# Moving low-part subtractions from GpSimd to VectorE, and reordering convolution taps, in a two-layer decoder step

## The diff under test

It has three parts. In `modulate`, the prompt's low parts `ulo` of blocks 4 to 7 are subtracted by VectorE, behind its own four, and no longer by GpSimd. In the FFN's first tile, the samples' columns are modulated in two halves of four blocks, the high product is one matmul of 320 columns per block, which waits for its half, and VectorE subtracts all eight `xlo` blocks instead of six. In the convolution, VectorE does six prompt taps fewer before the first sample's maximum (three instead of four behind each of four blocks, then 22 instead of 24) and they fall to `taps(4 * CW)` behind that maximum; GpSimd does the low part of block g2_2 before its last three sample taps and no longer behind them.

```diff
--- before.py
+++ after.py
@@ -434,7 +434,7 @@
                             nc.tensor.matmul(o, wlx[:, n % RING, k * P:(k + 1) * P], uhi[:, k, :], start=False, stop=False)
                         pe.wait_ge(*at("dve_ul", "samples"))
                         for k in range(KC):
-                            pe.wait_ge(*at("dve_ul" if k < KC // 2 else "pool_ul", k))
+                            pe.wait_ge(*at("dve_ul", k))
                             last = nc.tensor.matmul(o, hi[:, k * P:(k + 1) * P], ulo[:, k, :], start=False, stop=k == KC - 1)
                         last.then_inc(*ev("pe_z", name))
 
@@ -942,16 +942,13 @@
                     def first_tile(o, hi, lo, name):
 
                         for k in range(KC):
-                            pe.wait_ge(*at("act_x", k))
-                            nc.tensor.matmul(o[:, 0:SEQ], hi[:, k * P:(k + 1) * P], xhi[:, k, 0:SEQ], start=k == 0, stop=False)
-                        pe.wait_ge(*at("act_x", "samples"))
-                        for k in range(KC):
-                            nc.tensor.matmul(o[:, SAMP], hi[:, k * P:(k + 1) * P], xhi[:, k, SAMP], start=False, stop=False)
+                            pe.wait_ge(*at("act_x", ("samples", k // 4)))
+                            nc.tensor.matmul(o, hi[:, k * P:(k + 1) * P], xhi[:, k, :], start=k == 0, stop=False)
                         pe.wait_ge(*at("pool_w", "first"))
                         for k in range(KC):
                             nc.tensor.matmul(o, lo[:, k * P:(k + 1) * P], xhi[:, k, :], start=False, stop=False)
                         for k in range(KC):
-                            pe.wait_ge(*at("dve_x" if k < 6 else "pool_xl", k))
+                            pe.wait_ge(*at("dve_x", k))
                             last = nc.tensor.matmul(o, hi[:, k * P:(k + 1) * P], xlo[:, k, :], start=False, stop=k == KC - 1)
                         last.then_inc(*ev("pe_z", name))
 
@@ -1489,12 +1486,14 @@
                     ada(20, 22)
                     squares(1)
                     ada(22, 24)
-                    for k in range(KC):
-                        act.wait_ge(*at("dve_r", ("xn", 1, k)))
-                        nc.scalar.activation(xhi[:, k, 0:SEQ], x[:, k, 0:SEQ], ACT.Identity, bias=mod[:, 24 + k, 0:1],
-                                             scale=mod[:, 32 + k, 0:1]).then_inc(*ev("act_x", k))
-                    act.wait_ge(*at("dve_u2", "s2"))
-                    go("act_x", "samples", xhi[:, :, SAMP], acc[:, :, SAMP], ACT.Copy)
+                    for half in range(2):
+                        ks = slice(4 * half, 4 * half + 4)
+                        for k in range(4 * half, 4 * half + 4):
+                            act.wait_ge(*at("dve_r", ("xn", 1, k)))
+                            nc.scalar.activation(xhi[:, k, 0:SEQ], x[:, k, 0:SEQ], ACT.Identity, bias=mod[:, 24 + k, 0:1],
+                                                 scale=mod[:, 32 + k, 0:1]).then_inc(*ev("act_x", k))
+                        act.wait_ge(*at("dve_u2", ("s2", half)))
+                        go("act_x", ("samples", half), xhi[:, ks, SAMP], acc[:, ks, SAMP], ACT.Copy)
                     for j in range(FT):
                         split(j + 1)
                         if j >= 2:
@@ -1569,14 +1568,16 @@
                         V().tensor_tensor(ds, ds, per_batch(sh), ALU.add).then_inc(*ev("dve_u", "s2"))
 
                         def prompt(k):
-                            return mps[k][:, 0:SEQ]
+                            return mps[k][:, 0:SEQ] if k < KC // 2 else acc[:, k, 0:SEQ]
                         for k in range(KC // 2):
                             V().tensor_scalar(prompt(k), x[:, k, 0:SEQ], sc[:, k, 0:1], sh[:, k, 0:1], ALU.mult, ALU.add).then_inc(*ev("dve_u", ("p", k)))
                         if C.layer:
                             dve.wait_ge(*times("out_y", 32, C.layer - 1))
                         dve.wait_ge(*at("act_uh", "samples"))
                         V().tensor_tensor(ulo[:, :, SAMP], samples, uhi[:, :, SAMP], ALU.subtract).then_inc(*ev("dve_ul", "samples"))
-                        for k in range(KC // 2):
+                        for k in range(KC):
+                            if k >= KC // 2:
+                                dve.wait_ge(*at("pool_u", k))
                             dve.wait_ge(*at("act_uh", k))
                             V().tensor_tensor(ulo[:, k, 0:SEQ], prompt(k), uhi[:, k, 0:SEQ], ALU.subtract).then_inc(*ev("dve_ul", k))
 
@@ -1966,8 +1967,8 @@
                     state_update("d", P, 6)
                     head_gate("d", 3, 1, 2)
                     state_update("d", P, 7)
-                    gated(3, 0, behind=4)
-                    taps(24)
+                    gated(3, 0, behind=3)
+                    taps(22)
                     gated(3, 4, behind=4)
 
                     def conv_center():
@@ -2104,18 +2105,20 @@
                     V().tensor_tensor(sh, sh, shifted, ALU.add).then_inc(*ev("dve_u2", "sh"))
                     V().scalar_tensor_tensor(out=sc, in0=sc, scalar=1.0, in1=nine("ln1g"), op0=ALU.add, op1=ALU.mult).then_inc(*ev("dve_u2", "sc"))
                     rstd = deviation(1)
+                    for half in range(2):
+                        ks = slice(4 * half, 4 * half + 4)
+                        for k in range(4 * half, 4 * half + 4):
+                            nc.vector.tensor_tensor(x[:, k, :], u[:, k, :], rstd, ALU.mult).then_inc(*ev("dve_r", ("xn", 1, k)))
+                        xs, ds = (v[:, ks, SAMP].rearrange("p k (b t) -> p k b t", b=NB) for v in (x, acc))
+                        sc_, sh_ = (v[:, ks, 1:9].rearrange("p k (b t) -> p k b t", t=1).to_broadcast([P, 4, NB, TS]) for v in (sc, sh))
+                        dve.wait_ge(*at("dve_r", ("xn", 1, 4 * half + 3)))
+                        dve.wait_ge(*at("pe_m", ("var", 1)))
+                        V().tensor_tensor(ds, xs, sc_, ALU.mult).then_inc(*ev("dve_u2", ("s1", half)))
+                        dve.wait_ge(*at("dve_u2", ("s1", half)))
+                        V().tensor_tensor(ds, ds, sh_, ALU.add).then_inc(*ev("dve_u2", ("s2", half)))
                     for k in range(KC):
-                        nc.vector.tensor_tensor(x[:, k, :], u[:, k, :], rstd, ALU.mult).then_inc(*ev("dve_r", ("xn", 1, k)))
-                    xs, ds = (v[:, :, SAMP].rearrange("p k (b t) -> p k b t", b=NB) for v in (x, acc))
-                    sc_, sh_ = (v[:, :, 1:9].rearrange("p k (b t) -> p k b t", t=1).to_broadcast([P, KC, NB, TS]) for v in (sc, sh))
-                    dve.wait_ge(*at("dve_r", ("xn", 1, KC - 1)))
-                    dve.wait_ge(*at("pe_m", ("var", 1)))
-                    V().tensor_tensor(ds, xs, sc_, ALU.mult).then_inc(*ev("dve_u2", "s1"))
-                    dve.wait_ge(*at("dve_u2", "s1"))
-                    V().tensor_tensor(ds, ds, sh_, ALU.add).then_inc(*ev("dve_u2", "s2"))
-                    dve.wait_ge(*at("act_x", "samples"))
-                    for k in range(6):
                         dve.wait_ge(*at("pool_x", k))
+                        dve.wait_ge(*at("act_x", ("samples", k // 4)))
                         V().tensor_tensor(xlo[:, k, :], acc[:, k, :], xhi[:, k, :], ALU.subtract).then_inc(*ev("dve_x", k))
                     for j in range(FT):
                         split(j + 1)
@@ -2167,11 +2170,6 @@
                     pool.wait_ge(*at("dve_u", "sc"))
                     for k in range(KC // 2, KC):
                         G().tensor_scalar(acc[:, k, 0:SEQ], x[:, k, 0:SEQ], mod[:, KC + k, 0:1], mod[:, k, 0:1], ALU.mult, ALU.add).then_inc(*ev("pool_u", k))
-                    if C.layer:
-                        pool.wait_ge(*times("out_y", 32, C.layer - 1))
-                    for k in range(KC // 2, KC):
-                        pool.wait_ge(*at("act_uh", k))
-                        G().tensor_tensor(ulo[:, k, 0:SEQ], acc[:, k, 0:SEQ], uhi[:, k, 0:SEQ], ALU.subtract).then_inc(*ev("pool_ul", k))
                     if C.layer == 0:
                         low_of("small", 1)
                         pool.wait_ge(pre["pre_const"], 16)
@@ -2252,8 +2250,9 @@
                         if i < 3:
                             low_of(f"{name[:3]}{int(name[3]) + 2}")
                             conv_taps(9 + 5 * i, 14 + 5 * i)
-                    conv_taps(24, CW)
+                    conv_taps(24, 28)
                     low_of("g2_2")
+                    conv_taps(28, CW)
                     for q in range(SPLIT.index(("in", "g2_4", "g2_5")), len(SPLIT)):
                         low(q)
 
@@ -2265,9 +2264,6 @@
                                 pool.wait_ge(*at("dve_r", ("xn", 1, k)))
                                 G().tensor_scalar(acc[:, k, 0:SEQ], x[:, k, 0:SEQ], mod[:, 32 + k, 0:1], mod[:, 24 + k, 0:1], ALU.mult,
                                                 ALU.add).then_inc(*ev("pool_x", k))
-                            pool.wait_ge(*at("act_x", "samples"))
```

(2 more changed lines are left out.)

## What the kernel has to compute

```python
def trunk_layer(x, c, pos, lw, st, mla_past):
    mod = jax.nn.silu(c) @ lw['w_ada'] + lw['b_ada']
    sh1, sc1, g1, sh2, sc2, g2 = jnp.split(mod[:, None, :], 6, axis=-1)
    u = x * (1.0 + sc1) + sh1
    mix, new_st = mixer_branches(u, pos, lw, st, mla_past)
    x = layer_norm(DEEPNORM_ALPHA * x + g1 * mix, lw['ln1_g'], lw['ln1_b'])
    u2 = x * (1.0 + sc2) + sh2
    f = (jax.nn.silu(u2 @ lw['w1']) * (u2 @ lw['w3'])) @ lw['w2']
    x = layer_norm(DEEPNORM_ALPHA * x + g2 * f, lw['ln2_g'], lw['ln2_b'])
    return x, new_st
```

## Baseline

| what | value |
|---|---|
| device time, median of 3 | 1797.04 us (1794.95 to 1798.19) |
| profiled execution: its time, its span | 1794.95 us, 1793.0 us |
| TensorE busy | 1695.0 us, 95% |
| VectorE, ScalarE, GpSimd busy | 810.3 us, 733.4 us, 718.5 us |
| mean granted TensorE clock | 0.978 |
| one low half of a weight block on GpSimd (L2151) | 2381 ns mean |
| one prompt tap on VectorE (L1909) | 481 ns median; 4 in a row take 1.65 us |
| one sample tap on GpSimd (L2234, L2241) | 0.62 to 0.65 and 0.72 to 0.74 us |
| one `xlo` block on VectorE (L2119) | 497 ns least, 2464 ns most |

### Its profile

How to read it: one execution, slowest core, us unless ns; L and a number is a source line. 1 busy time by engine, 2 the same in 40 slices (tenths; PEclk the granted TensorE clock), 3 DMA queues, 4 the chain that set the end, 5 groups by cost and what they waited for, 6 DMA issues and landing times. The chain is left out here.

```text
span 1793.0 us, 29773 instructions
## 1 busy us (share of the span) xinstructions
PE 1695.0 (95%) x11010; PEld 1467.3 (82%) x11010; DVE 810.3 (45%) x1865; ACT 733.4 (41%) x1107; POOL 718.5 (40%) x458
## 2 busy tenths in 40 slices
PE   4999999999999989999979989999999999999997
PEld 2887889887668869998867879898866678899996
DVE  2464276656431353332255534865753323533323
ACT  2455634333534244442344554442354332444422
POOL 1444556646113433333333445655551234433331
PEclk8999999999999989999999999999999999999999
DMA  8365335437675344445624553352576744444440
GB/s 355 112 250 188 106 113 176 136 107 271 224 280 183 118 181 149 150 159 199 212 104 186 198 192 88 126 199 84 171 261 241 274 144 167 142 141 153 153 142 30
DMA packets 73521, 307.67 MB, mean 172 GB/s; under 512 B 15842, under 2 KB 25506, under 8 KB 43426
## 3 DMA queue, kind: packets, MB, share of 16 engines
q1 hardware_dynamic: 73378, 305.77, 48.8%
HBM read 291.81 MB, written 13.94 MB: 171 GB/s over the span
## 5 line engine op out<-in xcount | busy, mean ns | idle before, releaser
L2151 POOL TENSOR_TENSOR wlx<-ring,wh 128x1024 fp32r<-128x1024 f32 x172 | 409.6, 2381 | 635.9 <-ACT wh L1171 628.3
L454 PE MATMUL zps<-uhi,wh 128*128 128x320 f32 x1232 | 382.9, 323 | 2.3 <-DVE qabs L1635 1.7
L455 PE MATMUL zps<-ulo,wh 128*128 128x320 f32 x1232 | 368.8, 312 | 0.0
L1171 ACT ACTIVATE wh<-ring 128x1024 fp32r<-128x1024 f32 x172 | 182.2, 1060 | 356.4 <-PE zps L455 220.1
L2272 POOL TENSOR_TENSOR wlo<-ring,whi 128x1024 fp32r<-128x1024 f32 x66 | 160.3, 2429 | 307.7 <-ACT whi L1134 307.2
L454 PEld LDWEIGHTS zps<-uhi,wh 128*128 128x128 f32 x1232 | 235.3, 191 | 16.0 <-issue 7.7
L455 PEld LDWEIGHTS zps<-ulo,wh 128*128 128x128 f32 x1232 | 235.5, 191 | 0.9
L938 PE MATMUL zps<-xhi,whi 128*128 128x320 f32 x688 | 212.8, 309 | 0.0
L940 PE MATMUL zps<-xhi,wlo 128*128 128x320 f32 x688 | 212.6, 309 | 0.0
L939 PE MATMUL zps<-xlo,whi 128*128 128x320 f32 x688 | 212.6, 309 | 0.0
L459 PE MATMUL zps<-uhi,wlx 128*128 128x320 f32 x1232 | 206.2, 309 | 0.0
(11 more groups left out here) (288 smaller groups left out, 2520.3 us busy)
## 6 DMA issues: line engine op xcount, KB each, us to landing
ring<-wpack_dram SPq DMA_DIRECT2D x222, 1024.0 KB, 4.9
arena<-cache_dram SPq DMA_DIRECT2D x128, 320.0 KB, 4.8
arena<-stateA_dram SPq DMA_DIRECT2D x2, 2064.0 KB, 9.6
o_cn_s<-arena SPq DMA_DIRECT2D x2, 2064.0 KB, 11.8
arena<-stateD_dram SPq DMA_DIRECT2D x2, 2048.0 KB, 11.7
o_ret_s<-arena SPq DMA_DIRECT2D x2, 2048.0 KB, 11.0
x<-x_dram SPq DMA_DIRECT2D x2, 1280.0 KB, 9.6
o_y<-x SPq DMA_DIRECT2D x4, 640.0 KB, 3.0
```

The costliest lines, as they stand in the source:

```text
L454: nc.tensor.matmul(o, hi[:, k * P:(k + 1) * P], xh[:, k, :], start=k == 0, stop=False)
L455: last = nc.tensor.matmul(o, hi[:, k * P:(k + 1) * P], xl[:, k, :], start=False, stop=False)
L1171: nc.scalar.activation(wh[:, i, :], ring[:, g % RING, i * 1024:(i + 1) * 1024], ACT.Copy).then_inc(*ev("act_hq", (q, i), layer=layer))
L2151: G().tensor_tensor(low_ring(SPLIT[q])[:, half], ring_of(SPLIT[q])[:, half], wh[:, i, :], ALU.subtract).then_inc(*ev("pool_l", (q, i)))
```

## Measured

New time over old: 1.0066, so slower.

The changed kernel took 1809.41 us (median, 1806.05 to 1810.36) against 1797.0 us: a ratio of 1.0066, 95% interval 1.0045 to 1.0089, so it is slower by some 12 us (8 to 16).

The account below looks back on a forecast made before the run. The prediction took TensorE (95% busy) to bound the kernel, so only its waits count. Its terms, -2.4 + 5.4 + 2.5 - 1.4 = +4.1 us on 1797.0, gave 1801.1 us, range 1796.0 to 1804.8 us.

Parts of the forecast that it names:

- A new wait of 2.7 us per layer at the channel sum: Convolution: GpSimd's three sample taps behind g2_2's low part end near 450.0, TensorE wants the last at 447.36; +5.4 us.
- Six prompt taps moved behind the first maximum save the waits of 1.06 and 1.35 us: Convolution: maximum starts 2.4 us earlier, so both TensorE waits before its first sample transpose go; -2.4 us.
- The opening tile costs about 2 us in layer 0 and 0.5 us in layer 1: Opening tile: a VectorE low part waits out GpSimd's weight subtraction in layer 0, no such meeting in layer 1; +2.5 us.
- The first FFN tile gains 0.7 us per layer: First FFN tile: last xlo ready near 657.2 instead of 657.6, one matmul left instead of three; -1.4 us in all.

## Afterwards

### Why the prediction was wrong in size, and where it was right

The forecast was 1801.1 us (1796.0 to 1804.8), 4.1 us slower, with the larger part of it at the convolution's channel sum; measured were 1809.4 us, 12 us slower. The direction and the main place were right, the size was not.

The main cause: GpSimd makes the low part of the weight block g2_2 before its last three sample taps. The low part has to wait for ScalarE's high part, so the taps end 4.2 us behind it, and TensorE waits 2.6 us for the last tap at the channel sum in each layer. In five of six such waits its clock then fell to the lower level. On one chip the changed kernel was 15.1 us slower than the kernel before (10.9 to 19.4), and with only this order put back 5.4 us slower (2.9 to 8.1); the order alone, in the kernel before, cost 8.4 us (5.4 to 11.5). One run does not fit so well: on another chip the changed kernel with the order put back was 9.0 us slower (5.7 to 12.4). The order's share of the whole is therefore known as the largest, about two thirds, and no closer.

Step by step:

- *A new wait of 2.7 us per layer at the channel sum.* The wait is right: 2.62 and 2.63 us. This is the term that failed most in size, since only the wait was counted: +5.4 us were entered, and in the profiled execution it cost 9.8 us. The stretch around it, from the second sample's maximum to the third's, grew by 5.45 and 4.30 us: in layer 0 the channel sum behind the wait ran 4.63 us instead of 2.42 us at a granted clock of 0.50 of full speed, and the next tile began at that clock. With two taps behind the low part instead of three, in the kernel before, the waits were 1.25 us, the channel sum took its 2.42 us at full clock, and the kernel took +0.4 us (-2.0 to 2.9). Of the Trainium skill, the page "TensorE: Matmul & The Clock Gate", section "What's actually happening", says that the clock has two levels and depends on how busy TensorE has been lately. The stretches of layer 0 agree: 1.00 ahead of the wait, 0.50 and 0.51 in the 6 us behind it, 1.00 after.

- *Six prompt taps moved behind the first maximum save the waits of 1.06 and 1.35 us.* Wrong: -2.4 us were entered, and nothing was saved. In the changed kernel 0.94 and 1.13 us of the waits stayed, and that little is not the taps' doing: with the taps moved and GpSimd's order as before the waits were 1.19 and 1.30 us, and with the taps in place and only GpSimd's order changed they were 0.78 and 1.12 us. All six taps were taken from ahead of a point at which VectorE waits for TensorE anyway. Timeline of the kernel before:
```profile
408.92 11.05 DVE L1909 SCALAR_TENSOR_TENSOR taps_ps<-acc,smallw,taps_ps 128x256 f32<-128x256 f32 x28
422.20 0.50 DVE L1937 TENSOR_TENSOR zps<-zps,gt 128x320 f32<-128x320 f32 x1 [2.22 <-PE zps L422]
```
The 28 taps end 2.22 us ahead of the branch product that VectorE needs next; six fewer only lengthen that wait, to 4.57 us in the changed kernel. Between it and the maximum stand four blocks with four taps each, and the change leaves all sixteen there: 11.15 us from the product to the maximum, before and after.

- *The opening tile costs about 2 us in layer 0 and 0.5 us in layer 1.* Right in mechanism: a subtraction of two SBUF operands on VectorE lasted 2.44 us instead of 0.43 us, across GpSimd's weight subtraction of 2.35 us, and TensorE waited 1.96 us for it. The stretches grew by 2.05 and 1.18 us, so layer 1 was counted too low. The Trainium skill's page "SBUF — State Buffer", section "SBUF: two separate sides", says that a VectorE operation with two SBUF inputs and a GpSimd operation that reads SBUF take a shared pair of ports exclusively, the second waiting out the first; this trace agrees. Alone, this part made the kernel 5.2 us slower (2.2 to 8.3; 2.3 us by medians).

- *The first FFN tile gains 0.7 us per layer.* Wrong: nothing was gained in any profile. The forecast had VectorE's last low part ready 0.4 us sooner, because GpSimd would go to its weight subtraction 1.4 us sooner and meet VectorE earlier. Counted from the reciprocal of the deviation, in layer 0, GpSimd went 0.7 us sooner, as it then waits 2.61 us for ScalarE's high half, VectorE began its low parts 0.2 us later, and the last was ready 0.6 us later. TensorE's first matmul now waits 3.73 us for the samples' half instead of 1.47 us for the first prompt block, the second half another 1.42 us, and the tile's last matmul ends 0.3 to 0.6 us later. In one profiled execution of the changed kernel the next tile then ran at half clock (0.80 us per three matmuls instead of 0.44 us), and the stretch to the first gate product was 1.9 us longer in each layer; in another it ran at full clock, and the stretch was 0.3 and 0.4 us longer. That fall is not the change's alone: of ten such stretches with the matmuls as before two had it, of twelve with the changed ones nine. Their means are 19.8 and 21.0 us, so the tile costs some 1.2 us per layer. The tile's part alone made the kernel 2.3 us slower (-0.2 to 5.0), which whole times do not tell from nothing. With only the two low parts moved to VectorE and the matmuls left as they were, the stretch took 19.35 us, as before (19.41 and 19.57 us), so VectorE's load by itself was not the cost.

What failed at the channel sum is that the wait was entered at its own length. Of six waits of 2.6 us for the last tap in three profiled executions with the new order, five cost 4.3 to 5.5 us, and the one behind which the clock held cost 2.7 us: 4.4 us on the mean, where 2.7 us were entered. Which of them is followed by the low clock is luck as far as these runs show.

### What to carry to other kernels

A low-priority job moved ahead of the work that a busy TensorE waits for must be costed with the job's own wait: GpSimd stood idle 7.8 us for ScalarE with its last taps undone. Work taken from an engine is a gain only behind its last wait, so look for the next row with idle time before counting it: six taps taken from ahead of a wait of 2.22 us saved nothing. And when a change opens a gap of some microseconds in TensorE's work, read the granted clock behind comparable gaps and add what the following matmuls would take at the lower level, also when TensorE seems to have slack to start later. As the same gap is followed by the low clock in one execution and not in the next, a stretch is better judged from several profiles than from one pair: the FFN tile's cost was 1.9 us per layer in one and 0.3 to 0.4 us in another.

### What the runs showed of the hardware that was not expected

A gap of 2.6 us in TensorE's work, the wait for the last tap, was followed by the lower clock in five of six cases: both layers of the changed kernel, both of the kernel with the order alone, and layer 1 of the changed kernel's second profile, but not its layer 0. A gap of 1.25 us at the same place, with two taps behind the low part, was followed by it in two of four: not in the kernel before with only this order, but in both layers of the changed kernel with it. The cost behind one and the same gap was thus 1.3 or 3.0 us (short) and 2.7 or 4.3 to 5.5 us (long).

The kernels of this study also differed from run to run: the kernel before took 1789.9 to 1802.1 us in 25 runs on one chip. In one stretch that no part of the change touches, from 100 to 150 us, the granted clock was 1.00 in the profile of the kernel before and 0.93 in that of the order alone. What decides it is open.
